# Front buffers on the expert ring's bytes, and ten expert pieces loaded during the mixer's drain

### What does this kernel compute?

```python
xn = _rmsnorm(x, p['norm_mix'])
m, sr, sw = _mixer(xn, s_shift[l], pos, s_ret[l], s_rwkv[l], p)
x = x + m.astype(x.dtype)
x = x + _hier_moe(_rmsnorm(x, p['norm_ffn']), p)
...
# _mixer: proj = xn @ w_in; retention; RWKV-7; return merged @ p['w_out']
# _hier_moe:
g_logit = (xf @ p['router_group_w'] + p['router_group_b']).astype(F32)
e_logit = (xf @ p['router_expert_w'] + p['router_expert_b']).astype(F32).reshape(T, N_GROUPS, EXPERTS_PER_GROUP)
...
top_p, top_i = lax.top_k(e_prob, TOP_K)
...
h = (jax.nn.silu(jnp.einsum('td,edf->tef', xf, p['expert_w_gate']))
     * jnp.einsum('td,edf->tef', xf, p['expert_w_up']))
h = h * combine[..., None].astype(h.dtype)
y = jnp.einsum('tef,efd->td', h, p['expert_w_down'])
```

### What does the change do?

Buffers that only a turn's front uses are allocated from the right end of the on-chip memory, where the ring lies too. The ring is now placed at fixed bytes ahead of both phases, its places numbered from the right. Behind the last front SyncE waits until the front's buffers are no longer read, and issues the first ten pieces; this stands in its program ahead of the loads of the residual. The expert phase starts its loads at piece 10. GpSimd waits for the early pieces and passes their arrival on to the semaphores that TensorE waits for. A scratch output of ScalarE moves from the weights' buffer to `xn`.

```diff
+EARLY = 10
...
+class Pieces:
+    def __init__(self, nc, a):
+        self.a = a
+        self.top = nc.sbuf_top
+        self.ring = nc.alloc_sbuf_tensor_at("ring", [P, RING * PIECE], F32, offset=nc.sbuf_top - 4 * RING * PIECE)
+    def place(self, j):
+        at = RING - 1 - j % RING
+        return self.ring[:, at * PIECE:(at + 1) * PIECE]
+    def weights(self, j):
+        return self.a[("expert_w_gate", "expert_w_up", "expert_w_down")[j // QE % 3]][0, j // (3 * QE) * QE + j % QE]
+    def load(self, sp, j):
+        src = self.weights(j)
+        return sp.dma_start(self.place(j).rearrange("p (k f) -> p k f", f=src.shape[-1]), src.rearrange("(p k) f -> p k f", p=P))
...
+        def front_buf(name, shape):
+            return alloc(ctx, sb, name, shape, side="right")
...
-        room1 = buf("room1", [P, 3 * D + 2 * B * P])
+        room1 = front_buf("room1", [P, 3 * D + 2 * B * P])
...
-        wall = buf("wall", [P, 9, KT * P])
+        wall = buf("wall", [P, KT, KT * P])
+        wlast = front_buf("wlast", [P, KT * P])
...
             spread_rows(sp, KT)
+            early_pieces(sp)
             sp.wait_ge(sem("y_mm"), KT)
             sp.dma_start(keep["x"][:, 0:2, :], a["x_prompt"][0].rearrange("(t p) d -> p t d", p=P)).then_inc(sem("x2_in"), 16)
...
+        def early_pieces(sp):
+            sp.wait_ge(sem("front_end"), KT)
+            sp.wait_ge(sem("projected"), KT * USES)
+            sp.wait_ge(sem("gb_tanh"), KT)
+            sp.wait_ge(sem("stp_sent"), 16 * KT)
+            sp.wait_ge(sem("snew_sent"), 16 * KT)
+            for j in range(EARLY):
+                pieces.load(sp, j).then_inc(early[j // QE], 16)
...
-                nc.scalar.activation(wall[:, KT, :], keep["x"][:, tt, :], ACT.Square, accum_out=keep["xstat"][:, tt, 0:1]).then_inc(sem("x1_sq"), 1)
+                nc.scalar.activation(keep["xn"][:, 2, :], keep["x"][:, tt, :], ACT.Square, accum_out=keep["xstat"][:, tt, 0:1]).then_inc(sem("x1_sq"), 1)
...
-        ring = buf("ring", [P, RING * PIECE])
+        alloc(ctx, sb, "ring_room", [P, RING * PIECE], side="right")
+        place = pieces.place
...
-                for j in range(PIECES):
+                for j in range(EARLY if first else 0, PIECES):
                     if first and j == FIRST_LATE:
                         sp.wait_ge(sem("logit_mm"), 1)
                     if j >= RING:
                         sp.wait_ge(sem("stage_done"), rnd * STAGES + ((j - RING) // QE + 1))
...
                 nc.gpsimd.memset(xn[:, 2, :], 0.0).then_inc(sem("xn2_zero"), 1)
+                for j in range(EARLY):
+                    if j % QE == 0:
+                        pool.wait_ge(sem(f"early{j // QE}"), 16 * min(QE, EARLY - j))
+                    pool.sem_inc(sem(f"piece_in{j}"), 16)
```

More of the change, by code:

```diff
@@ L35 @@
 NOT_HERE = 1024.0
+PIECE = KT * DE
+RING = 19
+STAGES = 3 * NQ
+PIECES = QE * STAGES
+EARLY = 10
 LORA = 64
@@ L170, in hybrid_moe_step, with alloc @@
         keep = {}
-        def alloc(ctx, table, name, shape, dt=F32):
-            table[name] = ctx.enter_context(nc.sbuf_tensor(name, shape, dt))
+        def alloc(ctx, table, name, shape, dt=F32, side=None):
+            table[name] = ctx.enter_context(nc.sbuf_tensor(name, shape, dt, side=side))
             return table[name]
@@ L186, in hybrid_moe_step, with mixer_phase @@
         eps = alloc(top, keep, "eps", [P, 4])
-        mixer_phase(nc, a, o, k, w_in, alloc, sem, psum, cst, keep)
+        pieces = Pieces(nc, a)
+        early = [top.enter_context(nc.semaphore(f"early{n}")) for n in range(-(-EARLY // QE))]
+        mixer_phase(nc, a, o, k, w_in, alloc, sem, psum, cst, keep, pieces, early)
         sem.next_phase()
-        moe_phase(nc, a, o, k, alloc, sem, psum, cst, keep)
+        for n, handle in enumerate(early):
+            sem.named[f"early{n}"] = handle
+        moe_phase(nc, a, o, k, alloc, sem, psum, cst, keep, pieces)
         sem.next_phase()
-def mixer_phase(nc, a, o, k, w_in, alloc, sem, psum, cst, keep):
+def mixer_phase(nc, a, o, k, w_in, alloc, sem, psum, cst, keep, pieces, early):
     with ExitStack() as ctx:
@@ L225, in mixer_phase @@
         snew = room1[:, 3 * D + B * P:3 * D + 2 * B * P].rearrange("p (b v) -> p b v", b=B)
-        rdec = buf("rdec", [P, TP + P])
-        xt = buf("xt", [P, KT, TX])
-        rope = buf("rope", [P, 4, T])
-        wall = buf("wall", [P, 9, KT * P])
-        wslot = [wall[:, n].rearrange("p (k c) -> p k c", k=KT) for n in range(9)]
+        rdec = front_buf("rdec", [P, TP + P])
+        xt = front_buf("xt", [P, KT, TX])
+        rope = front_buf("rope", [P, 4, T])
+        wall = buf("wall", [P, KT, KT * P])
+        wlast = front_buf("wlast", [P, KT * P])
+        wslot = [w.rearrange("p (k c) -> p k c", k=KT) for w in [wall[:, n] for n in range(KT)] + [wlast[:]]]
         xroom = keep["x"][:].rearrange("p t d -> p (t d)")
@@ L243, in mixer_phase @@
         mlo = buf("mlo", [P, 2, C])
[L244 to L249, removed]
+        scanm = front_buf("scanm", [P, T])
+        pair = front_buf("pair", [P, 2])
+        lwa = front_buf("lwa", [P, T])
+        lga = front_buf("lga", [P, T])
+        lgb = front_buf("lgb", [P, T])
         mulora = buf("mulora", [P, 6])
@@ L253, in tok, with front_tok @@
             return buf(name, [P, T])
+        def front_tok(name):
+            return front_buf(name, [P, T])
         pro = ExitStack()
@@ L419, in mixer_phase @@
         ygate, ybias = buf("ygate", [P, TP]), buf("ybias", [P, TP])
[L420 to L425, removed]
+        mshift = [front_buf(f"mshift{n}", [P, TX + 1]) for n in range(3)]
+        r, kx, vx = front_tok("r"), front_tok("kx"), tok("vx")
+        thw, tha, gg = front_tok("thw"), front_tok("tha"), front_tok("gg")
+        kk0, kks, kkn = front_tok("kk0"), front_tok("kks"), front_tok("kkn")
+        kk, ba, kmod, lp, lpx = front_tok("kk"), front_tok("ba"), front_tok("kmod"), front_tok("lp"), front_tok("lpx")
+        ep, en, epx = front_tok("ep"), front_tok("en"), front_tok("epx")
         ar = buf("ar", [P, TT, 2, P])
         bt, kt = buf("bt", [P, TP]), buf("kt", [P, TP])
[L428 to L431, removed]
+        rkk, bonus = front_tok("rkk"), front_tok("bonus")
+        qr, kr, vr = front_tok("qr"), front_tok("kr"), front_tok("vr")
+        ta, tb = front_tok("ta"), front_tok("tb")
+        krx, vrx = front_buf("krx", [P, B // 2, 32]), front_buf("vrx", [P, B // 2, 32])
         sg, thg = tok("sg"), kks
-        ga, gb = tok("ga"), tok("gb")
+        ga, gb = front_tok("ga"), front_tok("gb")
         a2, a4, a8, nt = (buf(nm, [P, 4, C]) for nm in ("a2", "a4", "a8", "nt"))
@@ L445, in mixer_phase @@
         ys, yc, ysq, yrs = tok("ys"), tok("yc"), tok("ysq"), tok("yrs")
[L447 to L452, removed]
+        kvt = front_buf("kvt", [P, 4, P])
+        vd = front_buf("vd", [P, TT, P])
+        sc = front_buf("sc", [P, TP + P])
+        ks8 = front_buf("ks8", [P, 2, P])
+        vdiag = front_buf("vdiag", [P, 2, P])
+        stp = front_buf("stp", [P, P])
         os_ = ys
@@ L788, in pe_pass @@
                 mm(pe, M[0][:, 0:T], mean128[:], os_[:], True, True).then_inc(sem("omean_mm"), 1)
-        wst = {n: buf("wst_" + n, [P, P]) for n in ("w", "a", "ga", "gb")}
+        wst = {n: front_buf("wst_" + n, [P, P]) for n in ("w", "a", "ga", "gb")}
         def act_pass(act, i, n):
@@ L1422, in _, with moe_phase @@
                 pe_tail(pe)
-def moe_phase(nc, a, o, k, alloc, sem, psum, cst, keep):
+def moe_phase(nc, a, o, k, alloc, sem, psum, cst, keep, pieces):
     mult, add, sub = ALU.mult, ALU.add, ALU.subtract
@@ L1438, in moe_phase @@
         x, xn, stat, eps = keep["x"], keep["xn"], keep["xstat"], keep["eps"]
[L1440 to L1443, removed]
-        ring = buf("ring", [P, RING * PIECE])
+        alloc(ctx, sb, "ring_room", [P, RING * PIECE], side="right")
+        place = pieces.place
         FIRST_LATE = RING - 2
-        late = ring[:, FIRST_LATE * PIECE:]
+        late = pieces.ring[:, 0:2 * PIECE]
         xnt = late[:, 0:KT * T].rearrange("p (k t) -> p k t", k=KT)
@@ L1450, in moe_phase @@
         assert all(j % RING != 1 for j in range(PIECES - 3 * QE, PIECES))
-        gfin, junk_end = ring[:, PIECE:PIECE + D], ring[:, PIECE + D:PIECE + 2 * D]
+        gfin, junk_end = place(1)[:, 0:D], place(1)[:, D:2 * D]
         ysb = buf("ysb", [P, D])
@@ L1490, in quad @@
             return slice(i * CAP, (i + 1) * CAP)
-        def place(j):
-            return ring[:, (j % RING) * PIECE:(j % RING + 1) * PIECE]
         def loads_before(j):
@@ L1518, in load_round @@
                     sp.wait_ge(sem("stage_done"), rnd * STAGES)
-                for j in range(PIECES):
-                    q, m, i = j // (3 * QE), j // QE % 3, j % QE
+                for j in range(EARLY if first else 0, PIECES):
                     if first and j == FIRST_LATE:
@@ L1524, in load_round @@
                         sp.wait_ge(sem("stage_done"), rnd * STAGES + ((j - RING) // QE + 1))
```

(6 more changed lines are left out.)

### Where does the old version spend its time?

The page is one execution under the profiler, slowest core; times in us unless marked ns, Lnnn a source line. Parts: engine busy times, 40 slices in busy tenths (PEclk is TensorE's granted clock), DMA queues, the critical chain, the costliest instruction groups (busy, mean ns, idle before and its releaser), DMA issues. The chain is left out here.

```text
span 849.7 us, 17619 instructions
## 1 busy us (share of the span) xinstructions
PE 750.7 (88%) x6959; PEld 539.9 (64%) x6959; DVE 382.7 (45%) x952; ACT 180.6 (21%) x449; POOL 101.8 (12%) x110
## 2 busy tenths in 40 slices
PE   3699999999999999999999998785699977977974
PEld 1477878878878778878778775434565524534531
DVE  3134464575575575565664663624413222221224
ACT  3131321422413303313313222011010000000003
POOL 0000131041131210310410313100000000000000
PEclk9989999999999999999999999896599989888998
DMA  9943824725635536438437232203999999999993
GB/s 244 235 122 103 219 80 138 168 83 152 160 99 138 136 99 176 109 90 206 103 108 204 86 117 63 90 1 127 422 418 418 418 419 419 417 420 420 418 404 119
DMA packets 113241, 177.72 MB, mean 209 GB/s; under 512 B 8065, under 2 KB 93403, under 8 KB 100396
## 3 DMA queue, kind: packets, MB, share of 16 engines
q1 hardware_dynamic: 108236, 166.53, 58.5%
q0 software_dynamic: 2944, 9.18, 3.5%
q10 hardware_dynamic: 2016, 1.38, 0.7%
HBM read 168.71 MB, written 8.36 MB: 208 GB/s over the span
## 5 line engine op out<-in xcount | busy, mean ns | idle before, releaser
L268 PE MATMUL bank<-xt,wall 128*128 128x264 f32 (+1 forms) x1152 | 288.6, 397 | 6.9 <-PEq L139 6.1
L268 PEld LDWEIGHTS bank<-xt,wall 128*128 128x128 f32 x1152 | 213.7, 192 | 51.5 <-issue 12.9
L1640 PE MATMUL bank<-ring,xg 128*32 128x256 f32 x1024 | 72.9, 434 | 25.3 <-DMA ring<-in_expert_w_gate_dram 23.7
L1640 PEld LDWEIGHTS bank<-ring,xg 128*32 128x32 f32 x1024 | 39.7, 124 | 59.5 <-issue 39.5
L1612 PE MATMUL bank<-G,xn 128*128 128x128 f32 x384 | 46.4, 282 | 3.0 <-DVE G L1855 3.0
L1612 PEld LDWEIGHTS bank<-G,xn 128*128 128x128 f32 x384 | 44.8, 197 | 3.3 <-issue 3.1
L1676 PE MATMUL bank<-ysb,SW 128*128 128x512 f32 (+1 forms) x84 | 39.9, 610 | 0.0
L268 PE MATMUL bank<-wall,merged 128*128 128x512 f32 (+1 forms) x128 | 36.2, 569 | 2.6 <-DVE merged L1354 2.6
L1663 PE MATMUL bank<-ring,hT 128*32 128x512 f32 x256 | 29.3, 595 | 6.2 <-ACT hT L1740 6.2
L1871 DVE TENSOR_TENSOR x<-x,bank 128x512 f32<-128x512 f32 (+1 forms) x42 | 28.7, 684 | 9.4 <-PE bank L1676 9.4
L1886 DVE SCALAR_TENSOR_TENSOR th<-th,bank 128x256 f32<-128x256 f32 x8 | 3.4, 421 | 62.6 <-ACT th L1734 62.6
(11 more groups left out here) (378 smaller groups left out, 1190.9 us busy)
## 6 DMA issues: line engine op xcount, KB each, us to landing
wall<-in_w_in_dram SPq DMA_DIRECT2D x72, 512.0 KB, 4.1
ring<-in_expert_w_gate_dram SPq DMA_DIRECT2D x32, 1024.0 KB, 26.9
ring<-in_expert_w_up_dram SPq DMA_DIRECT2D x32, 1024.0 KB, 26.8
ring<-in_expert_w_down_dram SPq DMA_DIRECT2D x28, 1024.0 KB, 26.9
vbc<-scr_rows SPq DMA_DIRECT2D x16, 640.0 KB, 7.3
room<-in_state_ret_dram SPq DMA_DIRECT2D x8, 512.0 KB, 5.2
out_ret_s_dram<-room POOLq DMA_DIRECT2D x8, 512.0 KB, 3.9
wall<-in_w_out_dram SPq DMA_DIRECT2D x8, 512.0 KB, 3.6
```

The lines of the kernel that those rows point to most:

```text
L268: return nc.tensor.matmul(out, lhsT, rhs, start=start, stop=stop, skip_group_check=loose)
L1640: last = mm((GB, UB)[m][quad(i), 0:DE], xg[q % 2][:, kk, quad(i)], place(stage * QE + i)[:, kk * DE:(kk + 1) * DE], start=(kk == 0), stop= ...
```

### How fast was the old version?

| what | value |
|---|---|
| time, median of 3 runs (lowest to highest) | 850.51 us (850.17 to 852.86) |
| profiled execution, its own time | 851.27 us |
| its span | 849.7 us |
| TensorE matmuls busy | 750.7 us, 88% of the span |
| DMA queue of SyncE | 166.53 MB, 58.5% of 16 engines' span |
| TensorE idle ahead of the gate and up products (L1640), ended by gate weights landing | 23.7 us |
| DMA engines' busy share and rate, 600 to 800 us | 1.01, 418 to 419 GB/s |
| DMA engines' busy share and rate, 828 to 832 us | 0.88, 327 GB/s |

### Did it help?

The kernel now needs 1.7% less time.

The changed kernel takes 836.76 us (median of 4 runs, 835.65 to 838.14) against 850.71 us of the kernel before in the same measurement: ratio 0.9832, 95% interval 0.981 to 0.9855. Measured a second time, it took 837.70 against 848.01 us: 0.9871, interval 0.9855 to 0.9886.

The account below looks back on a forecast made before the run. The prediction took the expert weights' DMA stream to bound the expert phase; of 25.1 us loaded early, 14 would be given back at a full ring, leaving a 10.7 us lead. Its sum was 850.5 - 10.5 = 840 us, range 836 to 846.

Parts of the forecast that it names:

- the lead of the expert weights' stream: Expert phase: with 19 pieces landed at the stream's restart, it is 4.3 pieces, 10.7 us, ahead of the kernel before.
- the expert phase is bound by the weight stream: Expert phase: DMA engines at share 1.01 and 418 GB/s; 96 pieces of 1 MB take 241 us, last landing near 829.
- ten pieces fit in the drain: Idle DMA stretch after the last front: ten pieces, 25.1 us, end near 543, just clear of the residual's loads at 544.34.
- more than half of the 25 us would be given back: Before the first gate stage ends: ring full, DMA idle from 611 to 625, so 14 us are given back.
- 14.7 pieces as landed in the kernel before: Expert phase of the kernel before: pieces landed from 588 to 625 us at 2.51 us each, set against 19 after.
- TensorE would catch up with the stream: Expert phase after the restart: places come free faster than pieces land, so TensorE catches up about two quads later.
- the end would follow the last piece: End of the expert phase: once TensorE has caught up, the kernel's end again follows the last weight piece.
- The restart: Expert phase: first gate stage done at about 622.9, the stream starts again at about 625 with 19 pieces landed.
- the sum: Whole kernel: 850.5 - 10.5 = 840 us.
- The feared slower case: Drain: ten pieces start late and hold back the residual; some 13 us lost at the router, about 853 us; slower, chance 0.03.

Follow-up runs that it names:

- the placement alone: Changed kernel with EARLY = 0: new placement of buffers and ring kept, all 96 pieces loaded in the expert phase; 847.53 us against 849.01, ratio 0.9987.

### Why the prediction held, and which of its steps were off

The main cause of the faster time is the lead of the expert weights' stream. From the first weights issued in the expert phase to the end the kernel took 264.1 us without early pieces (mean of three traces) and 253.3 us with ten (mean of two), so 10.9 us less. The prediction worked out 10.7 us for it and took 10.5 off in its sum; that these figures lie so close is in part luck, as errors in it cancelled (below). The time was forecast as 840 us with a range of 836 to 846; it was 836.76 us, near the lower end, and, in a second measurement, 837.70 us.

- That the expert phase is bound by the weight stream was right. With the gather products of the first quad done twice in the kernel before, the first gate stage came 4.4 us later and the kernel took 848.6 us against 849.01, no change. The stream ran at 420 GB/s beside it. The Trainium skill, page "DMA: Bandwidth & Descriptors", section "Where 436 GB/s comes from", puts the ceiling of the memory fabric at 435.2 GB/s, and the rate is near it. The same section says that between HBM and SBUF the HBM side binds, at about 358 GB/s for each core, half of a stack's 716; this kernel, on one core, ran above that, so the measurement decides.
- That ten pieces fit in the drain without holding anything up was right. They moved at 415 GB/s from 516 to 541 us, the residual's loads were issued at 542.78 behind them, and from the second turn's weights to the expert weights the trace took 534.56 us against 535.05. The broadcast of rows issued just ahead of the pieces on the same queue was not slowed: GpSimd waited 11.56 us for it against 11.53. The Trainium skill, page "DMA: Bandwidth & Descriptors", section "Queues, rings and completion order", says that each DMA engine consumes one ring's descriptors in order, and the equal wait fits it.
- That more than half of the 25 us would be given back was right, and so was the reason. The ring was full and the stream stood still from 609.2 to 621.7 us, 12.5 us; the forecast was 611 to 625. With five pieces early the kernel took 837.69 us and with ten 837.70, with four 838.71 in another measurement: once 19 pieces have landed before the first gate stage ends, an earlier start of the stream buys nothing. And what bounds the kernel there has changed: the doubled gather, free before, took the changed kernel to 841.02 us, and made the way from the first weights to the end 257.5 us.
- The size of the lead came out of errors that cancelled. The prediction put 14.7 pieces as landed in the kernel before when the stream would restart. In that kernel's window from 588 to 624.1 us, so up to 4.8 us behind the start of its first gate stage, the engines moved 410 GB/s, which is 14.1 pieces. By that the lead is 4.9 pieces or 12.3 us (an estimate from this rate). Up to TensorE's last long wait for weights, at the last quad's gate stage, 11.7 us were measured; the stream had restarted at 205 GB/s from 621.6 to 623 us before it was back at 422. Behind that wait another 0.8 us were lost, most of it in a slower gate stage, and 10.9 remained.
- That TensorE would catch up with the stream was right, but not how soon. Two quads were forecast; its first wait for gate weights, 2.42 us, now ends at 707.1 us at the fifth quad, where before it was 0.75 us at 661.3 at the third. In all it waits 17.6 us in place of 23.7.
- That the end would follow the last piece was off. The last long wait is for the gate pieces of the last quad, 5.04 us until 798.45, with that quad's up and down pieces still to come; from there TensorE's and the other engines' own work takes 38.2 us to the end, and none of the down products is held up by weights. In the kernel before the last long wait was of the same kind: 3.87 us until 812.51, then 37.2 us to the end.
- Two more terms were off. The restart was put at 2.1 us after the first gate stage; it was some 1.2 us (done at 616.98 + 3.55 = 620.5, bytes at 621.7). And the sum left the start of the expert phase where it was, while in the trace after the weights were issued 2.0 us earlier, 1.55 of it already there at the second turn's weights. This part is not shown to belong to the change: in two traces without it that start lay at 50.03 and 48.28 us. With the placement alone the kernel took 847.53 us against 849.01, an interval that holds no change as well as two microseconds. So of the 13.95 us of the first measurement 10.9 are the lead, and the rest is not assigned; the second measurement gave 10.3.
- The feared slower case, the residual held back by late pieces, did not come about: SyncE waited 5.4 us for their landing, against 5.5 before.

### What carries over to other kernels?

An early start of a stream through a ring was worth here at most what the ring holds ahead of the first release: 19 places, less the some 14 pieces that had landed by then anyway, so about five pieces or 12 us, however many are loaded early. Work that out before giving up memory or rearranging buffers for it; five places freed early did as well as ten here (837.69 against 837.70 us). Once the ring was full ahead of its first consumer, what was hidden before showed in the time: a gather that was free before cost 3.9 us. So the path from the router to the first stage is the next thing to shorten, which no run here did.

### What did the runs show of the hardware that was not expected?

A load of 25 us at 415 GB/s beside the last back cost the other engines nothing that can be seen: the stretch from the mixer's second turn to the expert phase took 534.6 to 535.2 us in all eight traces, four of them with ten or five pieces in it and one with four. After a stop of 12.5 us the transfers were under way again some 1.2 us after the stage that released them, at 205 GB/s from 621.6 to 623 us and at 422 from 623 to 625. A gate stage for which TensorE had not waited took 3.66 us at a granted clock of 1.00 (681.29 us in the changed kernel); the last one, behind a wait of 3.7 to 5.5 us, took 5.0 us at a clock of 0.72 to 6.5 us at 0.56, over the eight traces. The stretch ahead of the second turn's weights scattered by 3 us between the traces (46.97 to 50.03 us), so the stretches behind it were compared.
